# Ten pairs of FFN panels instead of eight, and a fourth block product of a pair split a second time

**Profiler page.** One profiled execution on the slowest core, in us unless ns is written; L12 is line 12 of the kernel. 1 busy time (PEld: TensorE's weight loads), 2 busy tenths in 40 slices (PEclk: granted clock), 3 DMA queues, 4 the chain that ended last, 5 costly groups with the idle time before them and its releaser, 6 DMA issues.

```text
span 3146.1 us, 45962 instructions
## 1 busy us (share of the span) xinstructions
PE 3096.7 (98%) x18874; PEld 2502.2 (80%) x18874; DVE 1267.5 (40%) x2645; ACT 417.9 (13%) x806; POOL 1175.2 (37%) x1181
## 2 busy tenths in 40 slices
PE   7999999999999999999999999999999999999999
PEld 5778887678777878888877788876777778788887
DVE  3334532454233464445243344234533234644432
ACT  2000001212111120000011000023021111210000
POOL 4755431210000338764366644302100003487542
PEclk9999999999999999999999999999999999999999
DMA  6564223441111224322225532234311113122221
GB/s 247 196 241 151 86 76 107 155 145 40 52 51 51 85 81 155 114 92 76 86 100 224 217 137 83 80 116 148 125 56 42 44 59 104 67 93 82 85 80 66
DMA packets 73520, 337.64 MB, mean 107 GB/s; under 512 B 10592, under 2 KB 27744, under 8 KB 40288
## 3 DMA queue, kind: packets, MB, share of 16 engines
q1 hardware_dynamic: 63936, 312.03, 27.8%
q0 software_dynamic: 6816, 18.88, 2.0%
q10 hardware_dynamic: 2560, 3.80, 0.3%
HBM read 326.55 MB, written 6.02 MB: 106 GB/s over the span
## 4 chain that ended last, share of the span: by engine, by line
PE 95%; DVE 2%; DMA 2%; ACT 1%; issue 0%; SPq 0%; DVEq 0%; ACTq 0%
PE ps L830 94%; DMA ws<-w_ada 1%; DVE ws L1987 1%; DVE u L1987 0%; DMA lp<-params 0%; ACT ws L1692 0%; DMA ring<-w_ada 0%; ACT u L1692 0%; DVE proj L1987 0%; PE ps L897 0%; DVE masked_room L2415 0%; DVE x L1990 0%; PE ps L1519 0%; DVE masked_room L1987 0%; DVE y L1987 0%
## 5 line engine op out<-in xcount | busy, mean ns | idle before, releaser
L830 PE MATMUL ps<-u,ring 128*128 128x272 f32 x5120 | 1259.7, 397 | 11.5 <-ACT u L1692 9.3
L830 PEld LDWEIGHTS ps<-u,ring 128*128 128x128 f32 x5120 | 950.2, 190 | 231.0 <-issue 27.1
L1987 DVE TENSOR_TENSOR ws<-ws,ps 128x272 f32<-128x272 f32 (+5 forms) x1258 | 497.1, 413 | 1347.2 <-PE ps L830 1331.2
L724 POOL TENSOR_TENSOR masked_room<-ring 128x512 f32<-128x512 f32 (+1 forms) x44 | 55.6, 1265 | 986.7 <-DVE pause L2741 653.3
L1692 ACT ACTIVATE ws<-ps 128x272 f32<-128x272 f32 (+1 forms) x398 | 154.6, 396 | 1260.1 <-PE ps L830 1260.0
L830 PE MATMUL ps<-y,ring 128*128 128x272 f32 (+1 forms) x1376 | 296.7, 353 | 0.0
L830 PE MATMUL ps<-y,ws 128*128 128x272 f32 (+1 forms) x1296 | 296.7, 370 | 0.0
L830 PEld LDWEIGHTS ps<-y,ring 128*128 128x128 f32 x1376 | 230.8, 190 | 50.5 <-issue 10.3
L830 PEld LDWEIGHTS ps<-y,ws 128*128 128x128 f32 x1296 | 227.2, 190 | 35.8
L830 PE MATMUL ps<-proj,ring 128*128 128x272 f32 (+1 forms) x1088 | 240.4, 366 | 1.5 <-DVE proj L1987 1.5
L1692 ACT ACTIVATE ws<-ws 128x272 f32<-128x272 f32 (+4 forms) x170 | 105.8, 633 | 868.7 <-DVE ws L1987 817.2
(11 more groups left out here) (219 smaller groups left out, 3037.2 us busy)
## 6 DMA issues: line engine op xcount, KB each, us to landing
ring<-w_up SPq DMA_DIRECT2D x88, 1024.0 KB, 4.8
ws<-w_ada SPq DMA_DIRECT2D x64, 1024.0 KB, 4.8
ring<-w_down SPq DMA_DIRECT2D x32, 1024.0 KB, 4.8
ring<-w_gate SPq DMA_DIRECT2D x32, 1024.0 KB, 4.8
ring<-w_in SPq DMA_DIRECT2D x22, 1024.0 KB, 4.8
ws<-cache SPq DMA_DIRECT2D x128, 128.0 KB, 3.1
ws<-cache POOLq DMA_DIRECT2D x128, 128.0 KB, 3.4
ring<-w_down SPq DMA_DIRECT2D x16, 768.0 KB, 4.1
```

What stands on the lines that cost most here:

```text
L724: nc.gpsimd.tensor_tensor(sums[:, 0], a21, a22, ALU.add).then_inc(w_sums.sem, 1)
L830: return nc.tensor.matmul(out, lhsT, rhs, start=start, stop=stop, skip_group_check=skip)
L1987: return V.tensor_tensor(out, a, b, op)
```

**Timings so far.**

- median of three runs: 3149.52 us (3148.24 to 3153.7)
- profiled execution: time, span: 3147.8 us, 3146.1 us
- mean granted TensorE clock: 0.997
- TensorE matmuls busy: 3096.7 us, 98%, 18874
- VectorE busy: 1267.5 us, 40%
- GpSimd busy: 1175.2 us, 37%
- ScalarE busy: 417.9 us, 13%
- DMA: 337.64 MB, 107 GB/s
- chain that ended last: TensorE 95%, VectorE 2%, DMA 2%, ScalarE 1%

**Computes.**

```python
D_MODEL = 1024
D_FF = ((8 * D_MODEL // 3 + 127) // 128) * 128      # 2816

def swiglu(u, w_up, w_down):
    h = u @ w_up
    a, b = jnp.split(h, 2, axis=-1)
    return (jax.nn.silu(a) * b) @ w_down
```

**Change tried.** All 20 panels behind the first two are done in pairs, ten of them. In each pair the second block product (raw lower-left weights by the lower half of u) is split as the other three are: products 2.1, 2.2, 2.3 in banks 0 and 3, with four more weight sums `in2` and four more token sums. `in2` lies where the second of two rooms for the first weight sums S1 was, so S1 of the next pair is made only after the last use of S1 (M5b). ScalarE's Silu for the first gate is one operation of 544 columns on the finished sum. Two of the sixteen blocks of inner token sums lie in rooms used otherwise at other times; some are written over the token block they replace. The first sums for the down projection are made within the last three pairs.

```diff
-PAIRS = 8
+PAIRS = 10
...
-        pair_s1 = ws[:, 0:2048].rearrange("p (b a k m) -> p b a k m", b=2, a=2, k=4)
+        pair_s1 = ws[:, 0:1024].rearrange("p (a k m) -> p a k m", a=2, k=4)
+        in2 = ws[:, 1024:2048].rearrange("p (s k m) -> p s k m", s=4, k=2)
...
                     inner_sums(f, r, "6", [in6[:, i] for i in range(4)], pair_s2[:, 0], pair_s2[:, 1])
                     if r == 1:
-                        inner_token_sums(f, 2)
+                        inner_token_sums(f, 1, True)
+                        inner_token_sums(f, 0, False)
+                        inner_token_sums(f, 0, True)
+                    inner_sums(f, r, "2", [in2[:, i] for i in range(4)], blocks[0][1], blocks[1][1])
+                    if r == 1:
+                        inner_token_sums(f, 2, False)
+                        inner_token_sums(f, 2, True)
...
                     inner_sums(f, r, "4", [inner_room(in4, i) for i in range(4)], blocks[0][3], blocks[1][3])
+                    pair_pe(pool, l, f, r, "2.3")
+                    pair_sums(pool, l, f, r, "4s4")
+                    for a, (a11, a12, a21, a22) in enumerate(blocks):
+                        nc.gpsimd.tensor_tensor(a12, a12, pair_s2[:, a], ALU.subtract).then_inc(pr_pool.sem, 1)
                     if r < PAIRS:
+                        pair_pe(pool, l, f, r, "M5b")
                         first_pair_sums(f, r + 1)
-                    for a, (a11, a12, a21, a22) in enumerate(blocks):
-                        pair_pe(pool, l, f, r, ("M2a", "M2b")[a])
-                        nc.gpsimd.tensor_tensor(a12, a12, pair_s2[:, a], ALU.subtract).then_inc(pr_pool.sem, 1)
...
                         plain(3 * a, raw(a, 0, 0), tok(0, 0), True, pr_pe)
...
+                    pair_sums(pe_, l, f, r, "6s4")
+                    six[0]()
+                    pair_sums(pe_, l, f, r, "2s4")
+                    pair_act(pe_, l, f, r, "first_b")
+                    two[0]()
+                    side_modulation(l, f, r, 0)
+                    six[1]()
+                    five(0)
+                    two[1]()
+                    pair_sums(pe_, l, f, r, "7s4")
+                    pair_dve(pe_, l, f, r, "6.7")
+                    seven_[0]()
+                    side_modulation(l, f, r, 1)
+                    five(1)
+                    seven_[1]()
+                    pair_sums(pe_, l, f, r, "4s4")
+                    pair_dve(pe_, l, f, r, "2.7")
+                    four[0]()
...
                     dve.wait_ge(h_done.sem, h_done.upto(l, n * FT + 2 * r))
                     pair_act(dve, l, n, r, "first_b")
-                    step("6", pair_first, pair_second)
+                    front("6", pair_first, pair_second, 1, 4)
+                    front("2", pair_first, pair_gate1, 0, 3)
+                    rear("6", pair_second, 1)
+                    rear("2", pair_gate1, 0)
...
+                    if r >= PAIRS - 2:
+                        for j0, j1 in (((0, 4),), ((4, 7),), ((7, 11), (11, 15)))[r - PAIRS + 2]:
+                            first_hidden_sums(l, n, j0, j1)
```

More of the change, by code:

```diff
@@ L119, in up_product @@
 def up_product(q, name):
[L121 to L124, removed]
+    return {"M1": (1, 2), "M2": (3, 10), "M6": (4, 9), "M7": (5, 11), "M5": (6, 12), "M4": (7, 13),
+            "M3": (8, 14)}[name][q]
 SEG = {0: (0, 0, 512), 1: (1, 0, 384), 2: (2, 0, 256), 3: (1, 384, 128)}
@@ L140 @@
 assert ADA_FIRST + ADA_UP == 9 * CHUNK
-PAIRS = 8
+PAIRS = 10
 SINGLE = FT - 2 * PAIRS
 QUARTER = HALF // 2
[L148 to L155, removed]
+HID_ROOM = (8, 9, 10, 11, 12, 13, 14, 4, 5, 6, 7, 0, 1, 2, 3)
 def chunk_of(l, f, r):
@@ L172 @@
 PAIR_PE = {n: i + 1 for i, n in enumerate(
-    ("M1a", "M1b", "6.1", "6.2", "M2a", "6.3", "M2b", "7.1", "7.2", "M5a", "7.3", "M5b", "4.1", "4.2", "4.3"))}
-PAIR_ACT = {n: i + 1 for i, n in enumerate(("first_a", "first_b", "gate1_a", "gate1_b", "gate2_a", "gate2_b"))}
+    ("M1a", "M1b", "6.1", "6.2", "2.1", "2.2", "6.3", "M5a", "2.3", "7.1", "7.2", "M5b", "7.3", "4.1", "4.2", "4.3"))}
+PAIR_ACT = {n: i + 1 for i, n in enumerate(("first_a", "first_b", "gate1", "gate2_a", "gate2_b"))}
 PAIR_DVE = {n: i + 1 for i, n in enumerate(
-    [f"{x}.{k}" for x in (6, 7) for k in range(1, 8)] + ["c22_a", "c22_b"] + [f"4.{k}" for k in range(1, 8)] +
+    [f"{x}.{k}" for x, a, b in ((6, 1, 6), (2, 1, 6), (6, 6, 8), (2, 6, 8), (7, 1, 8)) for k in range(a, b)] + ["c22_a", "c22_b"] + [f"4.{k}" for k in range(1, 8)] +
     ["c12_a", "c12_b"])}
-POOL_STEPS = ("S2a", "S2b", "6s1", "6s3", "6s2", "6s4", "S3a", "S3b", "7s1", "7s3", "7s2", "7s4",
+POOL_STEPS = ("S2a", "S2b", "6s1", "6s3", "6s2", "6s4", "2s1", "2s3", "2s2", "2s4", "S3a", "S3b", "7s1", "7s3", "7s2", "7s4",
               "4s1", "4s3", "4s2", "4s4")
@@ L187, in pair_pool @@
         k = ("S1a", "S1b").index(name) + 1
-        return base + (k if r == 1 else 2 + per * (r - 2) + len(POOL_STEPS) + k)
+        return base + per * (r - 1) + k
     if name in POOL_STEPS:
@@ L191, in pair_pool @@
     k = ("S4a", "S4b").index(name) + 1
-    return base + 2 + per * (r - 1) + len(POOL_STEPS) + (2 if r < PAIRS else 0) + k
+    return base + 2 + per * (r - 1) + len(POOL_STEPS) + k
 DOWN_CHUNKS = ((0, 4), (4, 4), (8, 3))
@@ L409, in build @@
         in7, in4 = (v.rearrange("p (s a) (b k) m -> p s a b k m", s=2, b=2) for v in (in7, in4))
-        inner_tok = proj[:, 16:22, :].rearrange("p a (b n) -> p (a b) n", n=HALF)
+        last_inner = sb("last_inner", [P, HALF])
         pair_first, pair_second, pair_third = sq[:, 0, :], sq[:, 1, :], rs
@@ L420, in inner_room, with inner_tok, gate_sum @@
             return v[:, i // 2, 0, i % 2]
-        def hid_sum(c, i, k):
-            return rs[:, 0:HALF] if (c, i, k) == (0, 3, 3) else hid_sums[c][:, 4 * i + k, :]
+        def inner_tok(t, i):
+            if i == 2:
+                return (tsum[:, t, 0:2, QUARTER:HALF] if t else u[:, 4:6, QUARTER:HALF])
+            if t == 0:
+                v = stage_out[:, 0:HALF] if i == 3 else rtail[:, HALF * i:HALF * i + HALF]
+                return v.rearrange("p (k n) -> p k n", k=2)
+            n = 3 * (t - 1) + (0, 1, None, 2)[i]
+            v = proj[:, 20 + n // 2, HALF * (n % 2):HALF * (n % 2) + HALF] if n < 4 else \
+                u[:, n - 4, HALF:T] if n < 8 else last_inner[:, :]
+            return v.rearrange("p (k n) -> p k n", k=2)
+        def hid_sum(c, i, k):
+            if c == 0 and (i, k) == (3, 3):
+                return rs[:, 0:HALF]
+            return hid_sums[c][:, HID_ROOM[4 * i + k] if c == 0 else 4 * i + k, :]
+        def gate_sum(i, k):
+            return rs[:, 0:HALF] if (i, k) == (3, 3) else hid_sums[0][:, 4 * i + k, :]
         def out_sum(i, k):
@@ L524, in build @@
         pr_pool = signal("pair_weight_sums", 2 * POOL_PAIRS)
-        in_sums = signal("inner_token_sums", 2 * 12)
+        in_sums = signal("inner_token_sums", 2 * 16)
         mod_done = signal("mod_chunks", 9)
@@ L717, in block_sums @@
                     a11, a12, a21, a22 = w[:, 0:n, 0:P], w[:, n:2 * n, 0:P], w[:, 0:n, P:256], w[:, n:2 * n, P:256]
-                    if stage in ("up0", "up1") and place == 2 + 2 * PAIRS:
+                    if stage in ("down0", "down1") and place == 0:
                         pair_sums(pool, l, int(stage[-1]), PAIRS, "S4b")
-                    elif stage in ("up0", "up1") and place == 3 + 2 * PAIRS:
+                    elif stage in ("down0", "down1") and place == 1:
                         pair_pe(pool, l, int(stage[-1]), PAIRS, "4.3")
@@ L737, in first_pair_sums @@
                     for a, (a11, a12, a21, a22) in enumerate(pair_blocks(f, r)):
-                        nc.gpsimd.tensor_tensor(pair_s1[:, r % 2, a], a21, a22, ALU.add).then_inc(pr_pool.sem, 1)
+                        nc.gpsimd.tensor_tensor(pair_s1[:, a], a21, a22, ALU.add).then_inc(pr_pool.sem, 1)
                 def inner_sums(f, r, name, to, top, low):
@@ L746, in inner_sums, with inner_token_sums @@
                     nc.gpsimd.tensor_tensor(to[3], top[:, 2:4], to[1], ALU.subtract).then_inc(pr_pool.sem, 1)
-                def inner_token_sums(f, t):
+                def inner_token_sums(f, t, in_place):
                     def block(k0, half):
[L750 to L760, removed]
@@ new lines, in block @@
+                        v = tsum[:, t] if t else u[:, 4:8]
+                        return v[:, k0:k0 + 2, QUARTER * half:QUARTER * half + QUARTER]
+                    rooms = [inner_tok(t, i) for i in range(4)]
+                    at = 16 * f + 4 * (1, 0, 2, 3)[t]
+                    if t == 0 and f:
+                        pool.wait_ge(wkv_stored.sem, wkv_stored.upto(l, 3))
+                        pool.wait_ge(stored.sem, stored.upto(l, 3))
+                    if not in_place:
+                        pool.wait_ge(t_sums.sem, t_sums.upto(l, 4 * f + (t + 1 if t else 4)))
+                        nc.gpsimd.tensor_tensor(rooms[0], block(0, 1), block(0, 0), ALU.subtract).then_inc(in_sums.sem, 1)
```

(144 more changed lines are left out.)

28 lines of the change are left out of this document (2 added, 26 removed).

**Predicted.** The prediction took TensorE's streamed columns as the bound: 27.6 us saved over four up projections, less 3 us charged for GpSimd at projection starts, gave 3125 us, range 3118 to 3137.

**Outcome.** New time over old: 1.0104, so slower.

The changed kernel takes 3181.72 us (median of 4 runs, 3178.33 to 3189.54) beside 3148.88 us before: the ratio is 1.0104, 95% interval 1.0092 to 1.0116. It is 33 us slower where 24 us less was forecast. The profiled execution took 3189.54 us, its span is 3187.8 us; it is the slowest of the four runs.

The account below looks back on a forecast made before the run.

Parts of the forecast that it names:

- The step to the down projection should hide behind its first two products.: End of each projection: the passage to the down projection was to be covered by its first two products, costing nothing.
- TensorE's speed: Last 500 us: TensorE's time goes by columns streamed, 0.458 us per wide product, 0.231 us per narrow one.
- The saving of the second split: Each pair: eight wide products (3.66 us) become 14 narrow ones (3.23 us), so 24.36 us falls to 23.93 us.
- the rival that the prediction named: Pairs: GpSimd, with four more sums, sets the period instead of TensorE; slower by over 0.2% had chance 0.04.
- 22.7 us of its work in a pair: GpSimd in a steady pair: 19.9 us occupied plus four more sums of 0.7 us, within 23.93 us.
- The case in which it sets the pace: Pairs: added sums at 1.22 us and waits make GpSimd's period 24.9 us, total 3161 us; slower chance 0.04.
- 27.6 us of saved columns: Four up projections: the same panels fall from 246.2 us to 239.3 us each, saving 27.6 us together.
- 3 us of waits for GpSimd: Projection starts: nine more token-sum operations use up GpSimd's lead; 0 to 3 us per projection, 3 us in all.

**Why the prediction was wrong.**

The prediction was 3125 us with a range of 3118 to 3137; measured was 3181.72 us. Its direction was wrong.

**The main cause** is a part of the change to which the prediction gave no term, and so a cost of nothing: the fifteen first sums for the down projection (the sixteenth comes at the very end), which had stood between the steps of the last four single panels, went into the last three pairs, ahead of VectorE's part of block product 4. TensorE cannot go on to the second half of that product, its rear, before VectorE has read the first results out of the bank that the rear uses. It waits 2.9, 2.0 and 2.4 us in pairs 8, 9 and 10 of each of the four projections, 29.5 us in the profiled execution, and the lower clock behind these waits costs another 13.2 us. With exactly these sums, at full width, moved to places where VectorE had been idle, the kernel takes 3136.56 us, 0.9960 of the time before instead of 1.0104. That is 45 us.

**"The step to the down projection should hide behind its first two products."** This is the only sentence of the prediction that comes near the moved sums, and it looked at the wrong end of them. It asks whether the last sum is ready in time (TensorE waits 0.96 us for it in each projection); it does not ask what each sum holds up on its way through VectorE's queue. VectorE was busy only 40% of the span before, so that such sums can look free. In the trace VectorE starts the additions of product 4 at 2980.79 us, when the last of the four sums ahead of them ends, and TensorE goes on at 2981.46 us: time put between a product and the addition that it waits for is TensorE's time, however idle VectorE is elsewhere.

**The sums' own length was also larger than a row of before suggests.** In the kernel before they took 0.40 to 0.45 us each. After the change four of them took 4.17 us beside a GpSimd at work, and 1.48 us when it was idle. VectorE's additions with one input from PSUM show no such stretching: five on 136 columns took 1.37 us with GpSimd busy and 1.37 us with GpSimd idle. This fits the Trainium skill, "SBUF — State Buffer", section "🔬 SBUF: two separate sides", which says that VectorE and GpSimd lock one pair of ports for a whole instruction, also where the VectorE operation has two inputs in SBUF and the GpSimd operation reads SBUF. These sums have two, the additions one. The trace agrees in the durations; no run here took the ports apart.

**The clock.** The prediction took TensorE's speed as given. Behind seven of the twelve waits of 2 to 3 us the granted clock fell from 2.4 to 1.2 GHz, six times for 3 to 4 us at a loss of 1.7 us and once for 6 us at a loss of 3.0 us; behind the other five it stayed at 1.00. The length of the wait does not tell which: it fell behind waits of 2.04 us and stayed at 1.00 behind one of 2.91 us. Over the whole span 33.2 us were lost to the lower clock in place of 10.6, so that 13.2 of the 22.6 us more stand behind the moved sums. The rest lies elsewhere, as behind two waits of 2.1 and 2.3 us for modulation weights, or at 1009 us, where TensorE had waited for nothing, and part of it changes from kernel to kernel. With the sums cut to 8 columns, the waits in the pairs were 0.8 us or less, the clock stayed at 1.00 behind each, and the loss over the span was 10.6 us again. The Trainium skill, "TensorE: Matmul & The Clock Gate", section "HAM oscillation — how this bites in real kernels", warns only of idle gaps longer than any of these twelve; here gaps of 2.04 us were enough, and the measurement decides.

**The saving of the second split was nearly right.** Splitting the fourth block product was to shorten a pair from 24.36 to 23.93 us; measured were 24.06 us. So 0.30 us of 0.43 us a pair came, and 0.13 us x 40 pairs = 5 us of the forecast did not. TensorE's own rows give nearly the same, 24.40 us before and 24.06 us after. Why the last tenth is missing no run shows.

**GpSimd, the rival that the prediction named, was judged nearly rightly.** The prediction reckoned 22.7 us of its work in a pair; measured were 24.06 - 1.18 - 0.16 - 0.17 = 22.6 us, and in steady pairs it still waited 1.18 us for TensorE. The case in which it sets the pace, put at 24.9 us a pair, comes to 24.8 by the prediction's own numbers (19.9 + 4 x 1.22), so to about 3157 us and not 3161. At the start of the projections that have no modulation products beside their first pairs it came late: 3.9 us of waits in all, where the prediction charged 3 us. With its four added weight sums cut to 8 of 128 columns in three of the four projections the kernel still took 3176.50 us, 1.0080 of the time before.

**What the better places leave.** With the sums in better places the kernel is 14 us faster than before (3136.56 beside 3150.97 us; 0.9960, 95% interval 0.9946 to 0.9974) where 24.6 us were forecast, 27.6 us of saved columns less 3 us of waits for GpSimd. Of the difference of about 10 us the pairs' 0.13 us account for 5 and the wait at the step to the down projection (1.3 us, four times) for another 5. That last wait is for VectorE's last sum: in the last projection it ended 0.10 us before the third product of the down projection began, while GpSimd's sums had been done for 0.75 us. How much of it would be left without that sum no run shows cleanly: with the sums cut to 8 columns it was 0.7 us, and there VectorE's and GpSimd's sums ended together.

As a sum for the profiled execution: -27.6 us of columns, +5 us of pairs less short than counted, +29.5 us of waits behind the moved sums, +3.9 us at the first pairs, +3.5 us at the down projection, +3 us of longer waits for the loads of the modulation weights, +22.6 us of lower clock, together 40 us; the two spans differ by 41.7 us. The profiled execution is the slowest of the four, and the medians differ by 33 us; its clock was 0.990 where the others had 0.993 and 0.994. Why the clock differs from run to run stays open.

**What to carry to other kernels.**

When a change frees a stretch, look at what else had lived in it. Work of a helper engine that has to move costs nothing only if it lands behind the last step that the bound engine waits for; write down, for each new place, which wait it stands ahead of, and give it its slowest duration. A wait of 2 to 3 us in a dense stream of matmuls is to be priced at more than its length, here by 1.7 us where the clock fell behind it, 1.1 us on the mean of twelve waits.

**What was not expected of the hardware.**

- A subtraction of 272 columns by VectorE with both inputs in SBUF took 1.04 us beside GpSimd's additions and 0.37 us with GpSimd idle; two of them once took 2.94 us. Additions with one input in PSUM (five in 1.37 us, either way) kept their time.
- The granted clock fell behind a single gap of 2.9 us in a stream of matmuls that had been dense for 160 us, and was back at 1.00 within 5 us. Of twelve gaps of 2.04 to 2.93 us it fell behind seven; behind gaps of 0.8 us it did not. It also fell once, at 1009 us, in a stretch of small matmuls (64 of 64x8 in 2.04 us) without a wait.
- The changed kernel's four runs differ by 11 us (3178.33 to 3189.54) with mean clocks of 0.990 to 0.994; four runs of the kernel before differ by 6 us, nineteen others by 9 us.
